# Modulation part 3 moved behind the last spatial-gate products; the last block's second scan and both mixer norms by halves

**Profile.** The page is one execution under the profiler, slowest core; times in us unless marked ns, Lnnn a source line. Parts: engine busy times, 40 slices in busy tenths (PEclk is TensorE's granted clock), DMA queues, the critical chain, the costliest instruction groups (busy, mean ns, idle before and its releaser), DMA issues.

```text
span 729.2 us, 9484 instructions; the slowest of 8 cores (721.4 to 729.2 us)
## 1 busy us (share of the span) xinstructions
PE 605.3 (83%) x3047; PEld 275.2 (38%) x3100; DVE 471.1 (65%) x547; ACT 408.7 (56%) x507; POOL 149.5 (21%) x181
## 2 busy tenths in 40 slices
PE   0346696986359889899977999999999999999993
PEld 0122242463214334344433444446444444344441
DVE  1256979799596558969979988830234356789214
ACT  1447688977842578756595544723123467666311
POOL 2001000100100101222233210211001028875202
PEclk9769997998569999999999999999999999999997
DMA  8996812690994613973333344999438464999902
GB/s 183 227 220 170 140 23 37 90 171 1 212 204 162 116 29 59 154 136 58 59 59 58 58 84 69 203 170 169 87 58 149 83 116 87 222 211 170 177 2 115
DMA packets 23334, 87.45 MB, mean 120 GB/s; under 512 B 2805, under 2 KB 3061, under 8 KB 22264
## 3 DMA queue, kind: packets, MB, share of 16 engines
q0 software_dynamic: 18720, 63.58, 52.7%
q1 hardware_dynamic: 4568, 23.27, 9.3%
HBM read 144.11 MB, written 6.30 MB: 206 GB/s over the span
## 4 chain that ended last, share of the span: by engine, by line
PE 50%; DVE 17%; ACT 12%; issue 10%; DMA 10%; DVEq 1%; POOL 0%; ACTq 0%; POOLq 0%; SPq 0%
PE psum_all L751 14%; PE psum_all L800 11%; DMA sb_wring<-wada 8%; PE psum_all L896 5%; DVE ft_p L1661 3%; PE psum_all L882 3%; PE psum_all L684 2%; PE psum_all L738 2%; PE psum_all L561 2%; DVE ft_p L1664 2%; PE psum_all L859 2%; PE psum_all L546 2%; DVE ft L1600 2%; DMA x<-xs 2%; PE psum_all L509 2%
## 5 line engine op out<-in xcount | busy, mean ns | idle before, releaser
L751 PE MATMUL psum_all<-h,sb_wring 128*128 128x512 bf16 x753 | 172.2, 382 | 11.5 <-DVE ft L1603 6.4
L751 PEld LDWEIGHTS psum_all<-h,sb_wring 128*128 128x128 bf16 x768 | 74.7, 98 | 105.0 <-issue 20.5
L1211 ACT ACTIVATE ft<-psum_all,sb_pp 128x1024 f32<-128x1024 f32 x48 | 57.3, 1198 | 46.3 <-PE psum_all L751 46.3
L1600 DVE SCALAR_TENSOR_TENSOR ft<-psum_all,sb_pp,ft 128x1008 f32<-128x1008 f32 x48 | 60.6, 1262 | 24.4 <-ACT ft L1211 24.2
L1603 DVE SCALAR_TENSOR_TENSOR ft<-psum_all,sb_pp,ft 128x1008 f32<-128x1008 f32 x48 | 60.8, 1268 | 5.0
L800 PE MATMUL psum_all<-hid,sb_wring 128*128 128x512 bf16 x261 | 60.0, 385 | 1.0 <-DVE hid L1590 0.9
L467 PE MATMUL psum_all<-sb_csil,sb_wring 128*128 128x2 bf16 x384 | 11.9, 164 | 44.7 <-DMA sb_wring<-wada 33.5
L1661 DVE SCALAR_TENSOR_TENSOR ft_p<-psum_all,sb_pp,ft_p 128x510 f32<-128x510 f32 x48 | 35.7, 744 | 16.5 <-ACT ft_p L1272 16.5
L358 POOL DMA_DIRECT2D sb_wring<-wup x36 | 20.0, 556 | 122.9 <-PE psum_all L684 44.4
L882 PE MATMUL psum_all<-h_p,sb_wring 128*128 128x512 bf16 x188 | 42.2, 379 | 1.6 <-DVE ft_p L1664 1.4
L882 PE MATMUL psum_all<-h_p,wring 128*128 128x512 bf16 x188 | 42.0, 379 | 1.4 <-DVE ft_p L1664 1.2
(11 more groups left out here) (195 smaller groups left out, 1049.4 us busy)
## 6 DMA issues: line engine op xcount, KB each, us to landing
sb_wring<-wup POOLq DMA_DIRECT2D x36, 512.0 KB, 6.6
sb_wring<-wada POOLq DMA_DIRECT2D x24, 512.0 KB, 12.6
x<-xs SPq DMA_DIRECT2D x4, 2048.0 KB, 18.0
sb_wring<-wdn POOLq DMA_DIRECT2D x20, 384.0 KB, 8.6
sb_wring<-win POOLq DMA_DIRECT2D x13, 512.0 KB, 10.0
wring<-wup POOLq DMA_DIRECT2D x12, 512.0 KB, 7.8
wring<-wdn POOLq DMA_DIRECT2D x12, 384.0 KB, 12.0
xres<-xs SPq DMA_DIRECT2D x4, 1024.0 KB, 19.1
```

Source lines behind the costliest of these rows:

```text
L751: ins = pe.matmul(ps[:, b + t, :], lhsT=wcol(s, k, h), rhs=h2[:, k, cols(t)], start=k == 0, stop=k == 7)
L1211: act.activation(out=ft[:, o, h, :], in_=wide(b), func=AF.Identity, bias=pp[:, pcols("fb", fc)], scale=pp[:, pcols("fw", 48 + fc)]).then_i ...
L1600: dve.scalar_tensor_tensor(out=sv[:, :, 1:64], in0=pv[:, :, 0:63], scalar=pp[:, pcols("fw", fc)], in1=sv[:, :, 1:64], op0=ALU.mult, op1=AL ...
```

**Old kernel.**

- median of 3 runs: 730.25 us (729.32 to 730.42)
- profiled execution, span of the slowest core (core 6): 729.2 us
- spans of the eight cores: 721.4 to 729.2 us
- TensorE matmul busy: 605.3 us (83%)
- VectorE busy: 471.1 us (65%)
- ScalarE busy: 408.7 us (56%)
- chain that ended last, by engine: TensorE 50%, VectorE 17%, ScalarE 12%, DMA 10%

**Task.**

```python
def mixer(h, h0_fwd, h0_bwd, p):
    xr, yr, u, v = jnp.split(h @ p["w_in"], [LRU_WIDTH, 2 * LRU_WIDTH, 2 * LRU_WIDTH + SGU_WIDTH], axis=-1)
    xc = dw_conv(xr, p["lru_conv_w"], p["lru_conv_b"], LRU_CONV_LEFT)
    hf = rglru_direction(xc, h0_fwd, ..., False)      # scan forward
    hb = rglru_direction(xc, h0_bwd, ..., True)       # scan backward
    o_lru = jax.nn.gelu(yr) * (hf + hb)
    u = jax.nn.gelu(u)
    vc = jax.nn.gelu(v).reshape(bsz, n // CHUNK, CHUNK, SGU_GROUPS, SGU_GROUP_DIM)
    s = jnp.einsum("gpq,bnqgc->bnpgc", p["sgu_ws"], vc) + p["sgu_bs"].T[:, :, None]
    o_sgu = u * s.reshape(bsz, n, SGU_WIDTH)
    o = jnp.concatenate([rms_norm(o_lru, p["g_lru"]), rms_norm(o_sgu, p["g_sgu"])], axis=-1)
    return o @ p["w_out"], hf[:, -1], hb[:, 0]

# layer: sh1, sc1, g1, sh2, sc2, g2 = split(silu(c) @ w_ada + b_ada, 6)   (the modulation)
#   x = x + g1 * mixer(rms_norm(x) * (1 + sc1) + sh1)
#   x = x + g2 * conv_ffn(rms_norm(x) * (1 + sc2) + sh2)
```

**Patch.** TensorE makes half of part 3 (tiles 16, 17), then the gate products of groups 2 and 3, then tiles 18, 19, now in PSUM bank 7. VectorE runs the last block's first scan and the last two gate products without waiting for part 3, adds part 3's bias after the second scan, and puts the scale of the second norm behind the first two residuals. The last scan, its sum, its product with the gelu, its square, its share of the sum of squares and the root are made by token halves, and so are both mixer norms. The order of VectorE is then: norms of t = 1 (both), spatial-gate norm of t = 0, two residuals, the other norm of t = 0, scale, six residuals.

```diff
@@ -580,7 +580,8 @@
             ins.then_inc(*p_sgu.up(g))
 
         def sums_s():
-            bank2(4, (v_oo, ("s", 3)))
+            bank(5, (v_oo, ("s", 3, 1)))
+            bank(4, (v_oo, ("s", 3, 0)))
             for m in range(4):
                 pe.wait_ge(*a_sq.at(("s", m)))
                 for t in range(2):
@@ -589,11 +590,17 @@
 
         def sums_l(c):
             if c == 0:
-                bank2(6, (v_oo, ("l", 3)))
+                bank(7, (v_oo, ("l", 3, 1)))
+                bank(6, (v_oo, ("l", 3, 0)))
             pe.wait_ge(*a_sq.at(("l", c)))
             for t in (1, 0):
-                ins = pe.matmul(ps[:, 6 + t, :], lhsT=ones_bf[:], rhs=sql[:, c, cols(t)], start=c == 0, stop=c == 3)
-            ins.then_inc(*p_norm.up(("l", c)))
+                pe.matmul(ps[:, 6 + t, :], lhsT=ones_bf[:], rhs=sql[:, c, cols(t)], start=c == 0, stop=False)
+
+        def last_sums_l(t):
+
+            pe.wait_ge(*a_sq.at(("l", 3, t)))
+            pe.matmul(ps[:, 6 + t, :], lhsT=ones_bf[:], rhs=sql[:, 3, cols(t)], start=False, stop=True).then_inc(
+                *p_norm.up(("l", 3, t)))
 
         def sums_n2(t, b):
             bank(b, (v_nb, (t, 7)))
@@ -662,11 +669,15 @@
         pe.wait_ge(*sgu_in.at("ws"))
         sgu(0)
         sgu(1)
-        mods(3)
+        bank(MODB, (v_mod, (3, 1)))
+        mod(16, MODB)
+        mod(17, MODB)
         sgu(2)
         sgu(3)
+        mod(18, MODB)
+        mod(19, MODB)
         sums_s()
-        for c in range(4):
+        for c in range(3):
             sums_l(c)
 
 
@@ -678,8 +689,8 @@
             if ks[0] == 4:
                 bank(b, (v_res, ("o", t, m)))
             for k in ks:
-                if m == 0 and t == 1:
-                    pe.wait_ge(*v_oo.at(("l", k) if k < 4 else ("s", k - 4)))
+                if m == 0:
+                    pe.wait_ge(*v_oo.at(("l", k, t) if k < 4 else ("s", k - 4, t)))
                 src = ool[:, k, cols(t)] if k < 4 else oos[:, k - 4, cols(t)]
                 ins = pe.matmul(ps[:, b, :], lhsT=wcol(s, k, m), rhs=src, start=k == 4, stop=k == 3)
             if ks[-1] == 3:
@@ -687,9 +698,12 @@
                 if t == 0 and m % 2:
                     release(wo[m // 2][0], p_out, (t, m))
 
+        last_sums_l(1)
         for k in (4, 5, 6, 7, 0, 1, 2, 3):
             for m in range(6):
                 out(1, m, [k])
+            if k == 7:
+                last_sums_l(0)
         for t, m in [(1, 6), (1, 7)] + [(0, m) for m in range(8)]:
             out(t, m, range(4, 8))
             out(t, m, range(4))
@@ -982,6 +996,10 @@
         def sq_l(c):
             act.wait_ge(*v_ol.at(c))
             act.activation(out=sql[:, c, :], in_=ol[:, c, :], func=AF.Square).then_inc(*a_sq.up(("l", c)))
+
+        def last_sq_l(t):
+            act.wait_ge(*v_ol.at((3, t)))
+            act.activation(out=sql[:, 3, cols(t)], in_=ol[:, 3, cols(t)], func=AF.Square).then_inc(*a_sq.up(("l", 3, t)))
 
         act.wait_ge(*consts_in.at("cvec"))
         act.activation(out=csil[:], in_=cvec[:], func=AF.Silu).then_inc(*a_set.up("csil"))
@@ -1088,14 +1106,15 @@
         sq_s(0)
         sq_s(1)
 
+        sq_s(2)
+        sq_s(3)
+        rstd("s", ("s", 3), wide(4), 512.0)
         act.wait_ge(*v_lru.at((3, 2, "ix")))
         for c in range(3):
             sq_l(c)
-        sq_s(2)
-        sq_s(3)
-        rstd("s", ("s", 3), wide(4), 512.0)
-        sq_l(3)
-        rstd(("l",), ("l", 3), wide(6), 512.0)
+        for t in (1, 0):
+            last_sq_l(t)
+            rstd(("l", t), ("l", 3, t), ps[:, 6 + t, :], 512.0)
 
 
         def sq_n2(t, k):
@@ -1373,12 +1392,43 @@
             b = A if g % 2 == 0 else B
             dve.tensor_tensor(out=gu[:, g, :], in0=wide(b), in1=gu[:, g, :], op=ALU.mult).then_inc(*v_os.up(g))
 
-        def normed():
+        def last_scan(t):
+
+            s = unit(3, 2)
+            if t == 1:
+                dve.wait_ge(*v_st.at(3))
+                dve.wait_ge(*a_sqrt.at((3, 2)))
+                dve.wait_ge(*v_lru.at((3, 2, "ix")))
+                init = st[:, 3:4]
+            else:
+                init = s[:, 1, T:T + 1]
+            dve.tensor_tensor(out=s[:, 2, cols(t)], in0=s[:, 1, cols(t)], in1=s[:, 2, cols(t)], op=ALU.mult).then_inc(
+                *v_b.up((3, 2, t)))
+            dve.wait_ge(*v_b.at((3, 2, t)))
+            dve.tensor_tensor_scan(out=s[:, 1, cols(t)][:, ::-1], data0=s[:, 0, cols(t)][:, ::-1], data1=s[:, 2, cols(t)][:, ::-1],
+                                   initial=init, op0=ALU.mult, op1=ALU.add).then_inc(*v_lru.up((3, 2, "h", t)))
+
+        def last_gated(t):
+            f, b = unit(3, 1)[:, 1, cols(t)], unit(3, 2)[:, 2, cols(t)]
+            dve.wait_ge(*v_lru.at((3, 2, "h", t)))
+            dve.tensor_tensor(out=b, in0=f, in1=unit(3, 2)[:, 1, cols(t)], op=ALU.add).then_inc(*v_hs.up((3, t)))
+            dve.wait_ge(*v_hs.at((3, t)))
+            dve.wait_ge(*a_gelu.at(("y", 3)))
+            dve.tensor_tensor(out=ol[:, 3, cols(t)], in0=ol[:, 3, cols(t)], in1=b, op=ALU.mult).then_inc(*v_ol.up((3, t)))
+
+        def normed_s(t):
 
             dve.wait_ge(*a_rstd.at("s"))
             for m in range(4):
-                dve.scalar_tensor_tensor(out=oos[:, m, :], in0=gu[:, m, :], scalar=pp[:, pcols("gsgu", m)], in1=wide(4),
-                                         op0=ALU.mult, op1=ALU.mult).then_inc(*v_oo.up(("s", m)))
+                dve.scalar_tensor_tensor(out=oos[:, m, cols(t)], in0=gu[:, m, cols(t)], scalar=pp[:, pcols("gsgu", m)],
+                                         in1=ps[:, 4 + t, :], op0=ALU.mult, op1=ALU.mult).then_inc(*v_oo.up(("s", m, t)))
+
+        def normed_l(t):
+
+            dve.wait_ge(*a_rstd.at(("l", t)))
+            for m in range(4):
+                dve.scalar_tensor_tensor(out=ool[:, m, cols(t)], in0=ol[:, m, cols(t)], scalar=pp[:, pcols("glru", m)],
+                                         in1=ps[:, 6 + t, :], op0=ALU.mult, op1=ALU.mult).then_inc(*v_oo.up(("l", m, t)))
 
         def bias_rows():
 
@@ -1453,34 +1503,35 @@
         ix(0)
         conv(2, 0)
         conv(2, 1)
-        for c in range(4):
+        for c in range(3):
             for u in range(3):
                 scan(c, u)
-                if c == 3 and u < 2:
-                    sgu(u + 2)
             gated(c)
             if c == 0:
                 conv(3, 0)
                 mod(1, MODG)
             if c == 1:
                 conv(3, 1)
-            if c < 3:
-                ix(c + 1)
-                for u in range(3 if c + 1 >= SQDVE else 0):
-                    asq(c + 1, u)
+            ix(c + 1)
+            for u in range(3 if c + 1 >= SQDVE else 0):
+                asq(c + 1, u)
             if c == 1:
                 mod(2, MODG)
             if c == 2:
                 sgu(0)
                 sgu(1)
-                mod(3, MODG)
-        scale(w2, 32, "norm2")
-        normed()
-        dve.wait_ge(*a_rstd.at(("l",)))
-        for m in range(4):
-            dve.scalar_tensor_tensor(out=ool[:, m, :], in0=ol[:, m, :], scalar=pp[:, pcols("glru", m)], in1=wide(6),
-                                     op0=ALU.mult, op1=ALU.mult).then_inc(*v_oo.up(("l", m)))
-
+        scan(3, 0)
+        sgu(2)
+        sgu(3)
+        scan(3, 1)
+        mod(3, MODB)
+        last_scan(1)
+        last_gated(1)
+        last_scan(0)
+        last_gated(0)
+        normed_s(1)
+        normed_l(1)
+        normed_s(0)
 
         def res(t, m):
             dve.wait_ge(*p_out.at((t, m)))
@@ -1495,7 +1546,12 @@
             dve.scalar_tensor_tensor(out=nt[:, k % 4, :], in0=xres[:, k, cols(t)], scalar=w2[:, k, 0:1], in1=ps[:, 7 - t, :],
                                      op0=ALU.mult, op1=ALU.mult).then_inc(*v_nb.up((t, k)))
 
-        for m in range(8):
+        res(1, 0)
+        res(1, 1)
+        normed_l(0)
+        dve.wait_ge(*v_mod.at((3, 1)))
+        scale(w2, 32, "norm2")
+        for m in range(2, 8):
             res(1, m)
         for m in range(4):
             res(0, m)
```

**Effect.** Change in run time: +1.2%.

The changed kernel is slower: 739.17 us (median of 4 runs, 738.20 to 739.59) against 730.03 us, a ratio of 1.0124, 95% interval 1.0108 to 1.0140. The forecast was 727.0 us. The profiled execution took 737.8 us on its slowest core, which is core 6 again, so its lines stand beside those of before directly. That core came to the stretch 1.35 us later: VectorE's first spatial-gate product started at 190.54 us, before at 189.19 us.

The account below looks back on a forecast made before the run. VectorE was taken to set the pace: its 6.06 us wait goes, part is given back, the bank comes 4.0 us earlier, a slower clock costs about 1 us; net 3 us, so 727.0 us, range 724.2 to 729.6 us.

Parts of the forecast that it names:

- so the output products begin near 209.5 us, and the halves then come faster than the products use them.: TensorE's output products after the mixer norms: start near 209.5 us instead of 216.07 us, then never short of normalised halves.
- its other side: Output weights delayed 3 us by residual loads, clock halved in the new gap, 3 us more: 732 us; slower 0.08.
- That lies on the path in full: VectorE's wait for modulation part 3, before the last block's first scan: its removal claimed to count whole, 6.06 us.
- given back: Four half norms (2.8 us) and scale (0.24 us) between VectorE's second and third residual; bank only 4.0 us earlier, clock about 1 us.
- moves along: Everything after the products of the second token half, to the end, was claimed to shift with them; net 3 us.
- case for a slower kernel: Weights 3 us late, halved clock 3 us more, with 3 us of moved norms: 732 us; slower by over 0.2% 0.08.

**Why the prediction was wrong.**

The forecast was 727.0 us, faster; measured were 739.17 against 730.03 us.

**The main cause is the order of the half norms on VectorE.** With only the spatial-gate norm of t = 0 put ahead of the LRU norm of t = 1, the changed kernel took 730.85 us instead of 739.17 us, and its ratio to the kernel before fell from 1.0124 to 1.0016. In the profiled executions the stretch from VectorE's first gate product to TensorE's first feed-forward product became 5.2 us shorter (mean of eight cores), and the program behind it 2.2 us. The first six output products of t = 1 go to six PSUM banks, and the fifth writes the bank in which the spatial-gate root of t = 0 lies. The change put the four reads of that root last, behind the LRU norm of t = 1; that norm needs a root, the root a sum of squares, and TensorE made that sum only behind its wait for the last output weight. So the chain weight, sum (from 214.24 us), root, four LRU halves, four gate halves (to 221.71 us) stood ahead of the fifth product, and TensorE idled 5.33 us on core 6, 5.33 to 6.22 us on the eight cores. The Trainium skill says in "TensorE: Matmul & The Clock Gate", section "The mechanism", that matmuls start and end in program order, with no reordering. The trace agrees: of the 20 products behind the wait 12 went to banks that TensorE was already filling, and all 20 started from 221.87 us on.

**The step that failed: "so the output products begin near 209.5 us, and the halves then come faster than the products use them."** Data was not what held them: on core 6 all four gate halves of t = 1 were ready at 213.12 us and four products ran from 214.62 us, but the fifth started at 221.87 us. On the way from VectorE's first gate product that is 31.3 us; before, the fifth started after 29.9 us. In the kernel before, the profile shows four products at 216.07 us and the rest from 219.07 us, behind a wait of 1.08 us for VectorE; four is the number of free banks, and 219.07 us is just after the gate norm ended (218.93 us). The forecast took the four for the start of the stream and never asked what the fifth waited for. It also put their start down to the first normalised block, where they followed at once on the last two sums of squares. And while it named late output weights as its other side, it did not look up when they land: at 213.9 us, 26.6 us after their issue, so that no product could begin near 209.5 us on that core. In the kernel before they were in at 211.0 us, ahead of the start at 216.07 us, and so no row showed a wait for them.

**The wait that was removed was on the path, but not worth its 6.06 us.** With the modulation moved alone, and last scan and norms left whole, the kernel took 726.98 against 729.42 us (0.9970). The forecast's "That lies on the path in full" took the wait of the slowest core; on the eight cores it was 3.27 to 6.38 us, 5.1 us on the mean. With the modulation moved alone VectorE's gate norm ended 4.9 us earlier (mean, counted from its first gate product; 5.86 us on core 6), TensorE's first feed-forward product came 3.6 us earlier (58.1 instead of 61.7 us), and the program behind it took 1.0 us longer. On cores 1, 3, 5 and 6 the last output weight now came last; on core 6 the products began at 213.64 us, 0.3 us behind its landing. On the other four the bank still came last, and there the first feed-forward product stood only 1.0 us sooner (57.6 against 58.6 us, means). So the weight is a part of what is missing; the rest was not isolated.

The residual loads may have a share in the late weight: in the changed kernel they start at 197.2 instead of 201.8 us, released by the earlier scan, and the last weight of core 6 took 26.6 instead of 25.0 us, with the DMA engines busy throughout (share about 1.00 from 184 to 224 us). The Trainium skill, "DMA: Bandwidth & Descriptors", section "Issuing engines are not separate DMA queues", says that DMAs of all issuing engines run on the same 16 DMA engines and interleave; no run here isolates that. A kernel with the residual loads held back was not tried, so how much of the 1.6 us is theirs is open.

**The part "given back" was right, and near in size.** The norm between the second and third residual was forecast to cost an idle gap of some 3 us and about 1 us of clock. The gap was 3.23 us on every core. On core 6 the mean granted clock from 240 to 244 us, behind it, was 0.57, close to the lower of its two levels (1.2 GHz); eight products took 3.16 us from start to start, with that gap closed 1.72 us. From the first product of t = 0 to the feed-forward the stretch grew by 1.44 us there and by 1.8 us on the mean of the eight cores, but not on core 3, where the clock stayed at 1.00 behind the same gap (17.81 us, before 17.80 us). With that norm put ahead of the residuals the changed kernel took 733.41 against 729.42 us, 0.55% less than the change, and the gap fell to 0.44 us. VectorE had idled 11.61 us just ahead of those residuals, so the norm had room there.

**The halves themselves bring nothing that these runs show.** With both orders put right (the gate norm of t = 0 ahead of the LRU norm of t = 1, the LRU norm of t = 0 and the scale ahead of the residuals) the ratio is 0.9970 (0.9948 to 0.9992), with the modulation alone 0.9970 (0.9958 to 0.9982); from the first gate product to the first feed-forward product it is 58.9 against 58.1 us. Halving does not bring the first normalised block earlier: it is ready 20.6 us after the first gate product with halves, 20.3 us with whole norms and the modulation moved alone. And it frees the bank later, after 25.2 instead of 23.9 us on every core: from the bias of modulation part 3 to the first norm it is 7.4 instead of 6.6 us, and eight half norms take 5.35 us, four whole ones 4.85 us.

**What follows did not keep its length.** The forecast said that what follows "moves along"; from the first feed-forward product on the changed kernel took 476.8 instead of 475.0 us, on the mean of the eight cores (last section).

The forecast's case for a slower kernel named late weights and the fallen clock, for 732 us, but not the bank; the range, to 729.6 us, was too narrow on that side.

**What to carry to other kernels.**

Where a row of products stops after a few, count the buffers: here four ran and four were free, and what freed the fifth was the real gate of the stage. When work is split into halves, order them by who waits for the release of a buffer as well as by who needs the data, keep off that chain whatever stands behind a transfer, and price what the split adds ahead of that release (1.3 us here). Before pricing a wait that is to be removed, read it on every core, and look up when the next input lands that has no wait to show yet.

**What the runs showed of the hardware.**

The 2.10 us wait of TensorE ahead of its first feed-forward products is there in every kernel and on every core, but what follows it differs. On some cores the eight products behind it took 1.89 to 1.93 us, on others 2.29 to 3.25 us, and the rest of the program from there was 474.8 us long on the mean of the 23 core records of the first kind and 477.6 us on the 33 of the second kind. In the profile of the changed kernel with the gate norm of t = 0 put ahead of the LRU norm of t = 1 no core was of the second kind, with the LRU norm of t = 0 put ahead of the residuals as well seven were. One granted clock of each kind, behind that wait (cores 3 and 6 of the kernel before; columns as the first line of each names them):

```profile
core 3: us, PE busy (x) PEld busy (x) DVE busy (x) ACT busy (x) POOL busy (x), PEclk, DMA share, GB/s
253.00:257.00 4.00, 4.00 (x20) 1.82 (x19) 0.98 (x2) 1.38 (x3) 0.00 (x0) 1.00 0.42 83
```

```profile
core 6: us, PE busy (x) PEld busy (x) DVE busy (x) ACT busy (x) POOL busy (x), PEclk, DMA share, GB/s
253.00:257.00 4.00, 4.00 (x13) 1.49 (x11) 0.00 (x0) 0.77 (x2) 0.00 (x0) 0.58 0.49 99
```

The first runs at the full 2.4 GHz, the second mostly at 1.2 GHz: 20 and 13 products in 4 us. That fits the 2.2 us that the first of these two kernels gained behind its first feed-forward product, and the changed kernel's rest of the program, 1.8 us longer on the mean than before. Each trace is one execution, and what decides which kind a core falls into was not tried.
